# The first maximum ahead of the recurrence's queries, and the recurrence's rows turned in the scores' banks, in the last two mixers

### What is the reference?

```python
def second_block(x, w_in, w_out, ...):
    ...
    for l in range(DEPTH):                                  # DEPTH = 2
        xn = rms_norm_2(h, norm_mix[l])
        proj = xn @ w_in[l]
        (hq, hf, hi, hg, nq, kc, vc, ksl, vsl, ksw, vsw, ngate) = jnp.split(proj, IN_SPLIT_POINTS, axis=-1)
        o_hg = hgrn2_mixer(hq, hf, hi, hg, lb[l], hg_gnorm[l])
        o_nsa = nsa_mixer(nq, kc, vc, ksl, vsl, ksw, vsw, ngate, ...)
        mix = jnp.concatenate([o_hg, o_nsa], axis=-1)
        h = h + mix @ w_out[l]
        ...

# in hgrn2_mixer (the recurrence): 4 heads of 128
    qf = jax.nn.silu(q.astype(jnp.float32))
    ...
    o = rms_norm_2(o, g_norm) * jax.nn.silu(g...)

# in nsa_mixer: compressed, selected and window branch, each softmax(q k) v over 8 heads of 64
    o = (gate[..., 0:1] * o_cmp + gate[..., 1:2] * o_slc + gate[..., 2:3] * o_swa)
```

### Which lines change?

The first maximum of the attention comes ahead of `queries()` on VectorE. The recurrence's rows are turned into banks 4 and 5. `cmp_out` comes one step later on TensorE, and both `cmp_add` come behind `rows_lo("hr", ...)` on VectorE. The gates ask for no units ahead (`full(..., 0)`), and the wait for `ho` does not compute low parts.

```diff
@@ TensorE
                 def hgrn_rows(tt):
                     pe.wait_ge(ev("hrow"), 2 * i + tt + 1)
-                    out_rows(f"hr{L}", tt, 0)
+                    out_rows(f"hr{L}", tt, 0, 4)
...
-                     (9, 1): cmp_probs, (10, 1): lambda: cmp_out(0), (10, 2): lambda: cmp_out(1),
+                     (9, 1): cmp_probs, (11, 1): lambda: cmp_out(0), (11, 2): lambda: cmp_out(1),
                      12: lambda: hgrn_rows(0)}, (6, 6), weave, other_heads)
@@ VectorE
                 def gates():
                     for tt in range(TT):
-                        ps = full(f"hg{L}.{tt}")
+                        ps = full(f"hg{L}.{tt}", 0)
...
                 def hgrn_rows(tt):
                     if tt == 0:
-                        freed(f"ho{L}.1")
+                        dve.wait_ge(bank_free[fills[f"ho{L}.1"].bank], fills[f"ho{L}.1"].turn)
                         dve.wait_ge(ev("horstd"), i + 1)
...
-                queries()
                 dve.wait_ge(ev("qrstd"), i + 1)
-                soft(tags, {0: lambda: advance(1), 1: lambda: (diagonal(0), diagonal(1)),
+                soft(tags, {0: lambda: (queries(), advance(1)), 1: lambda: (diagonal(0), diagonal(1)),
...
-                            11: lambda: (gates(), cmp_add(0), cmp_add(1))})
+                            11: gates})
                 for tt in range(TT):
                     rows_lo("hr", tt)
+                for tt in range(TT):
+                    cmp_add(tt)
                 branch(2, 1)
                 for tt in range(TT):
                     rows_lo("nr", tt)
```

### Where does the old version spend its time?

How to read it: one execution, slowest core, us unless ns; L and a number is a source line. 1 busy time by engine, 2 the same in 40 slices (tenths; PEclk the granted TensorE clock), 3 DMA queues, 4 the chain that set the end, 5 groups by cost and what they waited for, 6 DMA issues and landing times.

```text
span 1332.4 us, 18605 instructions
## 1 busy us (share of the span) xinstructions
PE 1295.0 (97%) x7253; PEld 1117.5 (84%) x7253; DVE 875.9 (66%) x1185; ACT 707.4 (53%) x1182; POOL 105.6 (8%) x112
## 2 busy tenths in 40 slices
PE   6979999999999999999999999999999999999998
PEld 5868888887888888888998778888889887888887
DVE  5866665657645656566886666666677766666665
ACT  5764544446665544445654455555465544555553
POOL 1002000003201300001101020000021010100000
PEclk9999999999999999999999999999999999999999
DMA  9434656466523565655641155555556322556561
GB/s 373 168 127 152 230 171 212 168 191 206 174 80 111 191 207 173 211 173 187 222 142 65 64 161 188 191 189 190 176 189 206 113 79 86 174 187 191 190 188 45
DMA packets 62327, 224.43 MB, mean 168 GB/s; under 512 B 7192, under 2 KB 7328, under 8 KB 62240
## 3 DMA queue, kind: packets, MB, share of 16 engines
q1 hardware_dynamic: 59616, 214.23, 48.8%
q0 software_dynamic: 1904, 6.82, 1.6%
q10 hardware_dynamic: 720, 2.19, 0.4%
HBM read 222.16 MB, written 1.05 MB: 168 GB/s over the span
## 4 chain that ended last, share of the span: by engine, by line
PE 83%; DVE 10%; ACT 3%; issue 2%; POOL 1%; DMA 0%; ACTq 0%; POOLq 0%; DVEq 0%
PE ps L344 18%; PE ps L291 16%; PE ps L296 15%; PE ps L295 15%; PE ps L352 8%; PE ps L453 3%; DVE wlo L1577 3%; PE ps L488 2%; PE ps L817 2%; PE ps L511 2%; PE ps L342 1%; DVE xn L1619 1%; DVE x L1631 1%; ACT scr L1056 1%; DVE XT L1600 1%
## 5 line engine op out<-in xcount | busy, mean ns | idle before, releaser
L1577 DVE TENSOR_TENSOR wlo<-raw,whi 128x1024 fp32r<-128x1024 f32 (+1 forms) x402 | 480.0, 1213 | 266.4 <-ACT whi L1001 264.6
L1001 ACT ACTIVATE whi<-raw 128x1024 fp32r<-128x1024 f32 (+1 forms) x409 | 422.5, 1048 | 274.6 <-PE ps L344 172.6
L344 PE MATMUL ps<-XT,whi 128*128 128x512 f32 x1024 | 279.5, 394 | 0.0
L344 PEld LDWEIGHTS ps<-XT,whi 128*128 128x128 f32 x1024 | 177.3, 189 | 25.4
L291 PE MATMUL ps<-whi,HT_hi 128*128 128x512 f32 (+1 forms) x512 | 193.9, 379 | 1.0 <-DVE wlo L1577 0.5
L295 PE MATMUL ps<-wlo,HT_hi 128*128 128x512 f32 (+1 forms) x512 | 192.5, 376 | 0.0
L296 PE MATMUL ps<-whi,HT_lo 128*128 128x512 f32 (+1 forms) x512 | 192.4, 376 | 0.0
L352 PEld LDWEIGHTS ps<-XT,wlo 128*128 128x128 f32 x896 | 137.4, 189 | 18.9
L352 PE MATMUL ps<-XT,wlo 128*128 128x256 f32 x896 | 142.5, 281 | 0.0
L291 PE MATMUL ps<-whi,XT 128*128 128x512 f32 (+1 forms) x304 | 120.3, 396 | 6.7 <-DVE wlo L1577 4.4
L296 PE MATMUL ps<-whi,XT 128*128 128x512 f32 (+1 forms) x304 | 116.3, 383 | 0.0
(11 more groups left out here) (258 smaller groups left out, 1695.2 us busy)
## 6 DMA issues: line engine op xcount, KB each, us to landing
raw<-in_w_m SPq DMA_DIRECT2D x152, 512.0 KB, 4.1
raw<-in_w_n SPq DMA_DIRECT2D x108, 512.0 KB, 4.3
raw<-in_w_c SPq DMA_DIRECT2D x48, 512.0 KB, 4.3
raw<-in_w_o SPq DMA_DIRECT2D x32, 512.0 KB, 3.5
raw<-in_w_kv SPq DMA_DIRECT2D x16, 512.0 KB, 4.6
raw<-in_w_b SPq DMA_DIRECT2D x16, 512.0 KB, 3.9
raw<-in_w_w SPq DMA_DIRECT2D x16, 512.0 KB, 5.1
raw<-in_w_a SPq DMA_DIRECT2D x12, 512.0 KB, 9.2
```

The source lines that it names most:

```text
L344: m = pe.matmul(outs[f][:, :], hi[:, j, at(f)], both, start=(k == 0), stop=(k == KT - 1))
L1001: act.activation(whi[:, g % NSPLIT, 0:w], raw[:, g % NRAW, 0:w], ACT.Copy).then_inc(split_hi, 1)
L1577: dve.tensor_tensor(wlo[:, g % NSPLIT, 0:w], raw[:, g % NRAW, 0:w], whi[:, g % NSPLIT, 0:w].bitcast(F32), ALU.subtract).then_inc(split_lo, 1)
```

### What were the times without the change?

| what | value |
|---|---|
| median of three runs | 1334.51 us |
| profiled execution | 1334.26 us, span 1332.4 us |
| granted TensorE clock, mean | 0.997 of full speed |
| TensorE matmul busy | 1295.0 us (97%) |
| VectorE busy | 875.9 us (66%) |
| ScalarE busy | 707.4 us (53%) |
| chain that ended last | TensorE 83%, VectorE 10%, ScalarE 3% |
| VectorE low parts (L1577) | 402 instructions, 1213 ns on the mean |
| first row maximum of layer 3 (L1662) | 0.69 us, at 1035.24 us |
| chain from 1114.59 to 1118.37 us (layer 3) | VectorE L2210 0.61 and 0.70, VectorE L1602 0.76, issue 1.65 |

### What was predicted before the run?

TensorE bounds the kernel (97% busy); closing gaps at both ends of attention gives 0.8 plus 1.35 us, 2.15 us per layer, 4.3 us for two: 1330.2 us, taken as 1330.4 us, range 1329.2 to 1332.4 us.

### What happened to the run time?

The kernel needs nearly the same time, 0.29% less.

| what | before | after |
|---|---|---|
| median of 20 runs | 1336.92 us (1334.28 to 1340.15) | 1333.01 us (1330.69 to 1334.75) |
| ratio, 95% interval | | 0.9971 (0.9963 to 0.9978) |
| profiled execution, span | 1334.26 us, 1332.4 us | 1334.07 us, 1332.2 us |
| TensorE matmul busy | 1295.0 us | 1297.9 us |
| granted TensorE clock, mean | 0.997 | 0.996 |

A ratio of 0.9971 on a median of 1336.92 us is a gain of 3.9 us (2.9 to 4.9 us by the interval). The three runs that the prediction started from (1334.51 us) were among the shorter ones of the kernel before. The two profiled executions differ by 0.2 us only, so they must be compared piece by piece, not by their spans.

The account below looks back on a forecast made before the run.

Parts of the forecast that it names:

- The start of the attention: First step of each mixer's attention: maximum first starts exponentials about 1.4 us earlier, 0.1 to 0.2 us given back; 0.8 us.
- The bank that the rows waited for: End of attention: the rows' second turn, 0.86 us late for bank 7, would in banks 4 and 5 wait only for rows.
- The low part out of the gates' way: End of attention, VectorE: rows ready about 1 us earlier, as the 1.22 us low part no longer precedes the gates.
- The compressed products a step later: End of attention, TensorE: later products drop 0.29 us of waiting plus a short pause; TensorE's own work lasts to about 1115.3 us.
- What was feared: Behind the rows: low part and adds crowd VectorE, TensorE waits over 3 us more per projection; about 1338 us, slower chance 0.03.
- The starting time: Whole kernel before the change: 1334.51 us, from three runs, the time from which the forecast gain was taken.

### Why was the prediction right on the gain, wrong in one step of it and in the absolute time?

**The main cause.** TensorE bounds the kernel and stood still at both ends of each mixer's attention. In layer 3 these were 0.96 us at the start and 0.29, 0.86 and 1.68 us at the end; the change removes the first three, leaves the 1.68 us and adds one of 0.45 us. From the last sum ahead of the attention to the output projection's first product, layer 3 took 92.85 us before and 90.88 after, layer 2 92.81 and 90.89. That is 3.89 us for two layers, and the timed ratio of 0.9971 of 1336.92 us is 3.9 us. The prediction said 4.3 us from its sum and 4.1 us as its number. That it came so close is partly luck: for each layer it put the start about 0.3 us too low and the end 0.55 us too high.

**The start of the attention: right, a little too low.** The prediction took 0.8 us for each layer from putting the first row maximum ahead of the queries' elementwise work, since the later queries would hold up the recurrence's first level by 0.1 to 0.2 us. With this part alone the stretch fell by 1.12 and 1.16 us and the kernel ran at 0.9984 (0.9976 to 0.9993) of the time. The level started 10.56 us into the stretch with either order, so nothing was given back; the queries end 0.12 us ahead of it.

**The bank that the rows waited for: right, and all of the gain at the end.** The second half of the recurrence's rows waited 0.86 us for bank 7, which VectorE frees with the compressed branch's adds. With the rows in the scores' banks and the adds behind them that wait is gone, and the projection starts 9.05 us after the last scores instead of 9.85. With banks and adds put back and the rest of the change kept, TensorE waited 0.63 us for bank 7 and the end took 9.86 us, the gain all gone. In that kernel a 1.22 us low part of a weight unit stood ahead of the adds. By an estimate from its trace the adds would have been early enough without it, so this shows that the new banks are sufficient, not that they are the only way.

**The low part out of the gates' way: worth nothing with the new banks.** The prediction said that the rows are ready about 1 us earlier, as the low part no longer stands ahead of the gates. The rows were ready 1.1 us earlier, but TensorE was not there to take them: with the low part put back ahead of the gates the end still took 9.05 us, and the rows were ready 0.7 us ahead of their second turn. As soon as the bank is free, TensorE's own queue sets that turn.

**The compressed products a step later: the step that failed in the gain.** The prediction let these products drop a wait of 0.29 us and a short pause, took TensorE to be through with its own work at about 1115.3 us with no new wait, and so gave the end 1.35 us for each layer. The end gained 0.80 us. The products had covered the time until ScalarE copied the turned probabilities of the step before out of bank 6. Both turnings share that bank, and ScalarE does the gates' tanh and the next exponentials first: the copy started 2.53 us behind the last scores before and 2.52 us behind them after, so TensorE, now there sooner, waits 0.45 us for it. This new wait is 0.45 of the missing 0.55 us. By these numbers it took back what moving the products was meant to bring, since the 0.80 us won at the end are no more than the 0.86 us wait for the bank; moving them alone was not tried. With both products ahead of the last turning the wait vanished and the end took 8.42 us, 1.43 less than before and close to the 1.35 foreseen.

**What was feared did not come.** The adds, the low part and the attention rows behind the recurrence's rows did not hold up the projection: what remained at its start was the 1.68 us that was there before, the way from the last turn through ScalarE and VectorE. The price that the prediction put on this fear did not add up either: over 3 us lost in each of two projections on top of what was saved is over 1340 us from its start of 1334.51, not 1338.

**The starting time: the term that put the time outside the range.** The prediction subtracted its gain from 1334.51 us, the median of three runs within 0.6 us, and gave 1329.2 to 1332.4 us. Over 20 runs the kernel before had a median of 1336.92 us, 2.4 us higher, and a range of 1334.28 to 1340.15 us; the changed one had 1333.01 us, 0.6 us above the predicted range. From 1336.92 us even the predicted 4.1 us would have given 1332.8 us, outside the range; from 1334.51 us the measured 3.9 us would have given 1330.6 us, inside it. A range around the ratio would have held the result; three runs close together had not shown how far this kernel's times spread.

**One source of spread.** In the trace of the changed kernel layer 3's projection started 1.77 us earlier and lost 1.6 us at once, because the granted clock was 0.51 (1.2 GHz) from about 1117.3 to 1120.8 us. The Trainium skill, page "TensorE: Matmul & The Clock Gate", section "What's actually happening", says that a gate ahead of the array lets a share of the clock pulses through according to how busy the array has been. The trace agrees in so far as the fall came right behind the 1.68 us idle ahead of the projection. The fall does not come each time: over eight traces (the kernel before, the kernel after and its repeat, five variants) it came at 10 of the 16 projection starts, among them one of two in the kernel before. Whether the change makes it more frequent stays open; the timed gain of 3.9 us (2.9 to 4.9), which contains the falls, agrees with the sum of the shortened stretches.

### What carries over to other kernels?

Count an instruction moved away from a place twice: once for the wait that it had there, and once for the wait that it covered; look which copy or bank the next instruction needs before you call the place free. When two things stand ahead of a late result, ask what the waiting engine will do in the meantime: here the earlier rows had no taker once the bank was free. For changes of a few microseconds forecast the difference, and measure it in stretches between two fixed instructions, since the spread of whole runs (here 6 us) is larger than the gain.

### What did the runs show of the hardware that was not expected?

A TensorE idle of 1.68 us, in a kernel that is 97% busy, can be followed by a stretch at half clock (in the changed kernel from 1117.3 to 1120.8 us), and the same instructions get it in one execution and not in the next (10 of 16 projection starts). From the projection's first product to the next turning TensorE took 2.83 to 2.85 us without such a stretch and 4.20 to 4.42 us with it, a price of 1.4 to 1.6 us. In the trace with the first maximum alone layer 2's half clock lasted about twice as long, and the way took 5.26 us.

One such stretch also fell inside layer 3's mixer, in the repeat of the changed kernel: the clock was 0.51 from 1056.8 to 1060.1 us, and in the 3.8 us ahead of it TensorE had been busy for 3.29 us, with no wait longer than 0.5 us. That mixer took 92.54 us instead of 90.88. So a long idle is not needed for a fall.

Outside the clock the pieces repeat closely: in eight traces equal orders of instructions gave the same stretch within 0.04 us, so a trace settles a question of 0.1 us that the timed runs, with intervals of 2 to nearly 5 us, leave open.
